# Hybrid encoder block on eight cores: all u tiles ahead of pooling, state tables moved to GpSimd

## The chip, the cores and the metric

The program runs on all eight cores of one Trainium2 chip. The time is device microseconds of the slowest core. The 512 positions are cut in eight: each core owns 64 output rows and reads every weight itself, so no core waits for another, and every core streams the same 177 MB of weights from HBM.

## The reference, cut to what matters

One layer, float32 throughout, width 2048, 512 positions:

```python
h = rms_norm(x, norm_mix)
proj = h @ w_in                        # u = proj[:, :1024], v = proj[:, 1024:]
# u: 64 groups of 16 channels, each drives a complex diagonal state of 64
lam_bar = exp(lam * step);  b_bar = (lam_bar - 1) / lam * b
states[t] = lam_bar * states[t-1] + b_bar @ u[t]
y = Re(c @ states) + d_skip * u
g = gelu(y);  y_ssm = g * sigmoid(g @ w_glu + b_glu)
# v: trailing means over 2/4/8/16 positions minus the token, then a linear map per group
y_pool = (pooled @ w_pool + b_pool) * pool_scale
x = x + concat([y_ssm, y_pool]) @ w_out
h = rms_norm(x, norm_ffn)
x = x + (silu(h @ w_gate) * (h @ w_up)) @ w_down      # D_FF = 5632
out = rms_norm(x, norm_final)
```

## The kernel before

All weights come as 169 tiles of 128x2048 floats (1 MiB each) in one order, the stream (`tile_stream`, L58), which TensorE also uses them in. Before: 8 v tiles, then the 8 u tiles with the pooling tile and the eight out tiles of the pooled half (out 8 to 15) mixed in between them, then 4 glu tiles, out 0 to 7, and 132 tiles of gate, up and down. This document counts the tiles of the stream from 0.

SyncE issues every load in that order, and a load waits until the tile that had its slot before has been used (`load(n)`, L364 to L413; `w_used` counts used tiles). The slots are in `RAW_SLOT`: while the u tiles run, most of SBUF holds the transposed x, so only a few slots turn; the others open when the u tiles, and then the state rounds, are over. From tile 40 on the slots take turns in a cycle of 20, and the first seven of that cycle wait for the last state round (`wait_emptied(sp, LAST_C)`, and for the last gelu).

The u tiles need float32 accuracy from a faster format: each is split in a high and a low part. ScalarE makes `w_hi` (L463) and `H_hi` of x (L466), VectorE makes `w_lo` (L799) and `H_lo` (L806), and TensorE runs three products for each of 16 groups of a tile (L1385 to L1387). ScalarE squares x for the norm (L479), GpSimd adds the squares (`add_squares`, L746), and VectorE turns the sums into the factor of each token.

Each core computes the state in front of its own 64 rows from a table of powers of `lam_bar`, and its own rows by a scan. The 32 pairs of groups go in four rounds. A round needs a power table `lam` (`lam_table`, 24 instructions of three kinds, L663, L664, L675; L = the levels 1, 2, 4 up to 64 powers), transposed on TensorE as `lamTr` and `lamTi` (L1287) and copied out by ScalarE into `lamT`; a phase table `ph` (`phase_table`, L685 to L696); `bu` (b times u, L1308); `Z` (state in front, L1321). VectorE then runs `rot`, `front`, `own` (with a 1/0 table `rho_t`, L1065), and TensorE `C` (L1330), whose result becomes y. `lam` is one buffer: GpSimd begins the table of round r when `lamTi` of round r-1 has been transposed, and round r's `lamTr` waits on TensorE for that table.

The small jobs of TensorE stand at places written out by hand: `place(n, s, job)` puts a job behind group s of tile n. Each engine's order is written out by hand too.

Before, VectorE makes the powers and table 0 (`powers_and_table`, `last_of_table`), then phase tables of rounds 0 and 1 in one piece; GpSimd folds c with the factor of b (`output_products`, `output_blocks`), adds squares, and makes tables 1 to 3 and the phase tables of rounds 2 and 3.

## Time and profile before

| | us |
|---|---|
| three timed runs, median (lowest to highest) | 706.99 (706.71 to 715.65) |
| profiled execution, its own time | 705.1 |
| span of its slowest core (first to last instruction) | 703.5 |
| spans of the eight cores | 695.9 to 703.5 |
| busy: TensorE / VectorE / ScalarE / GpSimd | 497.9 / 189.5 / 78.6 / 116.8 |
| mean DMA rate over the span | 265 GB/s |

The profile is of core 0. In its rows PE is TensorE, PEld its weight load, DVE VectorE, ACT ScalarE, POOL GpSimd, SPq SyncE issuing DMAs. Times are us from the start of the span. A TensorE row may be merged from several matmuls, and one 512-column float32 matmul counts as more than one record.

### The profile page before, as it was taken

What the parts mean: (1) busy time and instruction counts of PE and PEld (TensorE: products, weight loads), DVE (VectorE), ACT (ScalarE), POOL (GpSimd) and SP (SyncE); (2) the same over time, 40 slices, a digit from 0 to 9 for tenths busy, and PEclk for the clock granted to TensorE, in tenths of its full rate; (3) what the DMA queues carried; (4) which work ended last, traced back from release to release, by engine and by line L of the source; (5) the groups of instructions that cost most, each with busy time, mean ns of one, the idle gap of its engine ahead of it and who ended that gap; (6) DMA issues with size and microseconds to landing.
All of it is one profiled execution on the core that took longest, in us unless ns stands there. A gap on an engine that the chain in (4) does not pass through costs nothing.

```text
span 703.5 us, 8119 instructions; the slowest of 8 cores (695.9 to 703.5 us)
## 1 busy us (share of the span) xinstructions
PE 497.9 (71%) x3080; PEld 296.8 (42%) x3080; DVE 189.5 (27%) x365; ACT 78.6 (11%) x126; POOL 116.8 (17%) x149
## 2 busy tenths in 40 slices
PE   3930997789996870699998566666666565666664
PEld 1310766377785760336553324233333333242321
DVE  4699383305767388110000000000000000000001
ACT  1160142220211210101000000000000000000002
POOL 0272028500698830000000000000000000000000
PEclk9985898899898585588888999999999999999997
DMA  8994187700558530799999999999999999999991
GB/s 257 333 342 172 37 252 250 234 5 11 170 191 295 174 120 0 218 331 339 342 347 336 342 326 352 338 338 342 336 337 346 335 346 334 347 341 334 339 343 79
DMA packets 26117, 186.63 MB, mean 265 GB/s; under 512 B 2912, under 2 KB 2912, under 8 KB 3808
## 3 DMA queue, kind: packets, MB, share of 16 engines
q1 hardware_dynamic: 26080, 186.12, 78.8%
q8 instruction: 25, 0.41, 0.3%
q14 instruction: 12, 0.10, 0.1%
HBM read 185.58 MB, written 0.52 MB: 265 GB/s over the span
## 4 chain that ended last, share of the span: by engine, by line
SPq 40%; PE 24%; DVE 16%; DMA 12%; issue 4%; ACT 3%; DVEq 0%; ACTq 0%
SPq L413 39%; DMA raw<-weights 12%; PE ps L1263 7%; PE ps L1385 4%; PE ps L1387 3%; PE ps L1386 3%; PE ps L1308 2%; DVE powers L786 2%; DVE hT L786 2%; DVE ZZ L786 1%; PE ps L1396 1%; DVE ZZ L1072 1%; DVE lam L663 1%; DVE hA L786 1%; DVE ZT L786 1%
## 5 line engine op out<-in xcount | busy, mean ns | idle before, releaser
L1263 PE MATMUL ps<-raw,H 128*64 128x256 f32 x1408 | 174.7, 396 | 72.8 <-DMA raw<-weights 72.8
L1263 PEld LDWEIGHTS ps<-raw,H 128*64 128x64 f32 x1408 | 111.8, 141 | 138.3 <-issue 105.1
L1263 PE MATMUL ps<-raw,F 128*64 128x512 f32 x352 | 88.5, 627 | 39.3 <-DMA raw<-weights 39.1
L1163 DVE SCALAR_TENSOR_TENSOR fr<-ps,fin,sl 128x256 f32<-128x256 f32 x11 | 5.3, 484 | 345.6 <-PE ps L1263 345.6
L1385 PE MATMUL ps<-w_hi,H_hi 128*128 128x512 f32 x128 | 56.8, 443 | 36.6 <-DVE H_lo L806 26.6
L771 POOL TENSOR_TENSOR gres<-res_row,gfin 128x512 f32<-128x512 f32 x1 | 1.3, 1270 | 442.0 <-DVE res_row L1244 442.0
L1263 PEld LDWEIGHTS ps<-raw,F 128*64 128x64 f32 x352 | 26.3, 141 | 90.0 <-issue 89.6
L1387 PE MATMUL ps<-w_hi,H_lo 128*128 128x512 f32 x128 | 53.9, 421 | 0.0
L1386 PE MATMUL ps<-w_lo,H_hi 128*128 128x512 f32 x128 | 53.8, 420 | 0.0
L1385 PEld LDWEIGHTS ps<-w_hi,H_hi 128*128 128x128 f32 x128 | 26.3, 205 | 46.0 <-issue 40.5
L1396 PE MATMUL ps<-raw,xg 128*80 128x512 f32 x64 | 30.4, 635 | 12.0 <-DMA raw<-weights 12.0
L1387 PEld LDWEIGHTS ps<-w_hi,H_lo 128*128 128x128 f32 x128 | 26.4, 206 | 6.1
L1386 PEld LDWEIGHTS ps<-w_lo,H_hi 128*128 128x128 f32 x128 | 26.5, 207 | 4.8
L746 POOL TENSOR_TENSOR sqsum<-sqsum,sqb 128x512 f32<-128x512 f32 x15 | 20.4, 1361 | 47.4 <-ACT sqb L479 45.8
L675 POOL TENSOR_TENSOR lam<-lam,lam_tmp_pool 128x512 f32<-128x512 f32 (+5 forms) x24 | 26.0, 1083 | 3.4
L1308 PE MATMUL ps<-u_ownT,bb 32*128 32x64 f32 x128 | 23.4, 338 | 3.5 <-ACT lamT L525 1.5
L1308 PEld LDWEIGHTS ps<-u_ownT,bb 32*128 32x128 f32 x128 | 21.1, 246 | 7.9 <-issue 7.9
L579 ACT COPY F<-ps 128x256 f32<-128x256 f32 x11 | 4.1, 372 | 180.6 <-PE ps L1270 180.6
L572 ACT ACTIVATE sl<-ps,fin 128x256 f32<-128x256 f32 x11 | 5.2, 473 | 162.8 <-PE ps L1263 162.8
L1396 PEld LDWEIGHTS ps<-raw,xg 128*80 128x80 f32 x64 | 10.0, 161 | 30.8 <-issue 30.8
L799 DVE TENSOR_TENSOR w_lo<-raw,w_hi 128x2048 fp32r<-128x2048 f32 x7 | 16.1, 2295 | 24.3 <-ACT w_hi L463 24.3
L806 DVE SCALAR_TENSOR_TENSOR H_lo<-xs,consts,H_hi 128x512 fp32r<-128x512 f32 x16 | 16.0, 1052 | 17.9 <-ACT sqb L479 17.7
(179 smaller groups left out, 440.1 us busy)
## 6 DMA issues: line engine op xcount, KB each, us to landing
raw<-weights SPq DMA_DIRECT2D x169, 1024.0 KB, 32.9
xs<-xT SPq DMA_DIRECT2D x4, 1024.0 KB, 18.8
bb<-blocks SPq DMA_DIRECT2D x1, 1536.0 KB, 7.8
xn<-x_near SPq DMA_DIRECT2D x1, 640.0 KB, 5.8
c_in<-c_in SPq DMA_DIRECT2D x1, 512.0 KB, 24.2
res_row<-x_own SPq DMA_DIRECT2D x1, 512.0 KB, 13.1
gfin<-norm_final SPq DMA_DIRECT2D x2, 256.0 KB, 28.0
out_rows<-res_row SPq DMA_DIRECT2D x2, 256.0 KB, 2.2
```

What stands on the lines that cost most here:

```text
L413: sp.dma_start(raw[slot][:, :], weights[n]).then_inc(raw_full[slot], 16)
L675: last = eng.tensor_tensor(dst, dst, t, add)
L746: nc.gpsimd.tensor_tensor(sqsum[:, :], sqsum[:, :], sqb[(k - 1) % len(sqb)][:, :], add) \
L786: step(nc.vector.tensor_tensor(o, a, b, op))
L799: nc.vector.tensor_tensor(w_lo[RAW_SLOT[n]][:, :], raw[RAW_SLOT[n]][:, :], w_hi[HI_SLOT[n]][:, :].bitcast(f32), sub).then_inc(lo_dve, 1)
L806: nc.vector.scalar_tensor_tensor(out=H_lo[:, k, :], in0=xs[:, k, :], scalar=gain[:, k:k + 1], in1=H_hi[:, k, :].bitcast(f32), op0=mult, op ...
L1263: ins = mm(ps[OWN * h:OWN * h + OWN, bank, at_:at_ + n], stationary, moving[:, n * h:n * h + n], start=first, stop=last)
L1308: ins = mm(ps[:, 6 + c, OWN * k:OWN * k + OWN], bb[rows, o + P * n:o + P * n + P], u_ownT[rows, n, :], start=True, stop=True)
L1385: mm(o, H_hi[:, kt, ts_], hi[:, cols], start=kt == 0, stop=False)
L1386: mm(o, H_hi[:, kt, ts_], lo[:, cols], start=False, stop=False)
L1387: ins = mm(o, H_lo[:, kt, ts_], hi[:, cols], start=False, stop=kt == KT - 1)
L1396: ins = mm(ps[0:VT, 4 + a, :], xg[:, kt, :], raw[RAW_SLOT[n]][:, NW * s:NW * s + NW], start=kt == 0, stop=kt == KT - 1)
```

## The change

It changes the stream and nearly every hand-written order ahead of the glu tiles:

- Stream: 8 v, 8 u, pool, out 8 to 15, 4 glu, out 0 to 7, then as before. So u tiles are 8 to 15, pool is 16, out 8 to 15 are 17 to 24.
- Slots: the load of tile 30 waits for tile 17, that of tile 31 for the last `lamTi`, 33 and 34 for the last `Z`, 41 for the last `front`, 44 and 45 for the last `C`, 46 for the last gelu. x_own is loaded ahead of tile 42. Many small buffers move.
- GpSimd makes the powers (`power_chain`, new) and table 0, and no longer adds squares. VectorE adds them, and makes the phase tables of rounds 0 and 1 one after the other.
- ScalarE makes the bulk of `rho_t`.
- The pooling matrix, the pooling map and out 8 to 15 stand behind the last u tile; `pmx` stands behind `front` of round 2 on VectorE.
- glu, sigmoid and the gating product go in two halves, and out 8 to 15 add into the same banks as out 0 to 7.

```diff
-    t = [("v", half, kq) for half in range(2) for kq in range(4)]
-    t += [("u", 0, 0), ("pool", 0, 0), ("u", 0, 1)] + [("out", kt, 0) for kt in (8, 9, 10)]
-    t += [("u", 0, 2)] + [("out", kt, 0) for kt in range(11, 16)] + [("u", 0, 3)]
-    t += [("u", 1, kq) for kq in range(4)]
+    t = [(kind, half, kq) for kind in ("v", "u") for half in range(2) for kq in range(4)]
+    t += [("pool", 0, 0)] + [("out", kt, 0) for kt in range(8, 16)]
...
+RAW_SLOT = [0, 1, 2, 3, 4, 0, 1, 2, 3, 4, 0, 1, 2, 0, 1, 6, 10, 2, 7, 11, 0, 8, 12, 1, 6, 9, 13, 14, 15,
+            10, 2, 16, 7, 20, 3, 11, 0, 8, 12, 1, 6, 18, 9, 13, 17, 19, 5, 14, 15]
...
+FREED_BY = {31: "table", 33: "Z", 34: "Z", 41: "front", 44: "C", 45: "C", 46: "gelu"}
+X_OWN_AT, GFIN_AT = 42, 46
...
+        place(9, 5, ("lamTr", 0))
+        place(9, 9, ("lamTi", 0))
+        place(11, 7, ("rstd", 0))
+        place(12, 4, ("ut", 0))
+        place(12, 6, ("Z", 0))
+        place_bu(0, (12, 7), (12, 8), (12, 9), (12, 10))
+        place(12, 15, ("lamTr", 1))
+        place(13, 2, ("lamTi", 1))
...
+        place(13, 15, ("lamTr", 2))
+        place(14, 4, ("lamTi", 2))
...
+        place(15, 15, ("pmat", 0), ("Z", 2))
+        place(16, 3, ("lamTr", 3), ("jpool", 0), ("lamTi", 3))
+        place_bu(3, (16, 3), (16, 3), (16, 3), (16, 3))
+        place(16, 3, ("Z", 3))
+        place(21, 3, ("C", 2))
+        place(26, 3, ("C", 3))
...
+        def power_chain(eng, step, settle):
+
+            for i in range(8):
+                step(eng.tensor_tensor(pw[:, i + 1], pw[:, i],
+                                       pw[:, i, :, 0, :].unsqueeze(2).to_broadcast([P, 2, 2, 32]), mult))
+                step(eng.tensor_tensor(ptmp[:, :, :, :], pw[:, i, :, ::-1, :], pws[:, i], mult))
+                settle()
+                step(eng.tensor_tensor(pw[:, i + 1], pw[:, i + 1], ptmp[:, :, :, :], add))
+                settle()
+                step(eng.tensor_scalar(pws[:, i + 1, :, 0, :], pw[:, i + 1, :, 1, :], -1.0, None, mult))
+                step(eng.tensor_copy(pws[:, i + 1, :, 1, :], pw[:, i + 1, :, 1, :]))
+                settle()
...
             gp.wait_ge(factor_rdy, 1)
+            power_chain(nc.gpsimd, step, settle)
+            gp.wait_ge(powers_rdy, 1)
+            lam_table(nc.gpsimd, step, settle, lam_tmp, 0)
...
             output_products(nc.gpsimd, step, settle)
-            add_squares(1, 4)
...
+            add_squares(13, KT)
+            dve.wait_ge(powers_rdy, 1)
+            phase_table(nc.vector, step, settle, ph_tmp[0], 0, RK)
             token_mean()
             token_rstd()
+            phase_table(nc.vector, step, settle, ph_tmp[0], RK, RK)
+            dve.wait_ge(ph_rdy, 2)
 
             wait_tile(dve, LAST_FRONT)
             nc.vector.memset(U[0:OWN, U_INDEX[3], :], 0.0).then_inc(u_cleared, 1)
-            lo(U_TILES[5])
+            lo(n[4])
```

What GpSimd does first, before the change: the products with c (`cfo`, `cft`), then sums of squares.

```order
L707 TENSOR_TENSOR cfo<-c_in,par 128x512
L708 TENSOR_TENSOR cft<-c_in,par 128x512
L709 TENSOR_TENSOR cfo<-c_in,par 128x512
L711 TENSOR_TENSOR cfo<-cfo,cft 128x512
L713 TENSOR_TENSOR cft<-c_in,par 128x512
L715 TENSOR_TENSOR cfo<-cfo,cft 128x512
L717 TENSOR_SCALAR cfo<-cfo 128x512
L752 MEMSET cft 128x1
L746 TENSOR_TENSOR sqsum<-sqsum,sqb_103 128x512
```

And now, ahead of the same products: the last of eight equal steps of the power chain, its last copy, and the beginning of table 0.

```order
L699 TENSOR_TENSOR powers<-powers 128x128
L701 TENSOR_TENSOR power_tmp<-powers,powers_signed 128x128
L703 TENSOR_TENSOR powers<-powers,power_tmp 128x128
L705 TENSOR_SCALAR powers_signed<-powers 128x2x32
L706 COPY powers_signed<-powers 128x2x32
L708 COPY power_tmp<-powers 128x64
L681 MEMSET lam 128x8
L682 MEMSET lam 128x8
L692 TENSOR_TENSOR lam<-lam,powers 128x16
L693 TENSOR_TENSOR lam_tmp<-lam,powers_signed 128x16
```

Forty-one instructions of the power chain and the 24 of table 0 now stand ahead of GpSimd's first product with c, and TensorE waits for them inside its second u tile (`place(9, 5, ("lamTr", 0))`).

ScalarE around the end of the fourth u tile, before the change (`w_hi_43` there is that of the fifth u tile and already made; `stok` is the root, `U` the u rows copied out):

```order
L463 CAST w_hi_43<-raw_47 128x2048
L517 ACTIVATE stok<-vtok 128x4
L501 ACTIVATE U<-ps,rtok 128x512 x3
L501 ACTIVATE U_own<-ps,rtok 64x512
L501 ACTIVATE U<-ps,rtok 64x512
L532 COPY u_ownT<-ps 128x256
L463 CAST w_hi_44<-raw_45 128x2048
```

And now:

```order
L516 ACTIVATE U<-ps,rtok 128x512 x3
L516 ACTIVATE U_own<-ps,rtok 64x512
L516 ACTIVATE U<-ps,rtok 64x512
L472 CAST w_hi_43<-raw_47 128x2048
L547 COPY u_ownT<-ps 128x256
L472 CAST w_hi_44<-raw_45 128x2048
```

The high part of the fifth u tile (tile 12) has moved behind the five copies of u.

TensorE behind the last u tile, before the change (`SS,cf` is C of round 1, `U_own` ut, `u_ownT,bb` bu, `U,lamT` Z, `g_f` the first two glu tiles):

```order
L1330 MATMUL ps<-SS,cf 32x64 x16
L1293 MATMUL ps<-consts,U_own 128x64 x4
L1308 MATMUL ps<-u_ownT,bb 128x64 x16
L1321 MATMUL ps<-U,lamT 64x64 x32
L1263 MATMUL ps<-raw_55,g_f 64x256 x8
L1263 MATMUL ps<-raw_47,g_f 64x256 x8
L1287 MATMUL ps<-consts,lam 128x128 x16
L1308 MATMUL ps<-u_ownT,bb 128x64 x16
L1321 MATMUL ps<-U,lamT 64x64 x32
```

And now (`consts,v_sb` is the pooling matrix, `raw_55,PL` tile 16, `pm_sb` the turning of the pooling result, `raw_47,pmx` tile 17, the first out tile):

```order
L1294 MATMUL ps<-consts,U_own 128x64 x4
L1309 MATMUL ps<-u_ownT,bb 128x64 x16
L1339 MATMUL ps<-consts,v_sb 128x64 x8
L1324 MATMUL ps<-U,lamT 64x64 x32
L1412 MATMUL ps<-raw_55,PL 64x256 x8
L1288 MATMUL ps<-consts,lam 128x128 x8
L1271 MATMUL ps<-consts,pm_sb 128x128 x4
L1288 MATMUL ps<-consts,lam 128x128 x8
L1309 MATMUL ps<-u_ownT,bb 128x64 x16
L1324 MATMUL ps<-U,lamT 64x64 x32
L1263 MATMUL ps<-raw_47,pmx 64x512 x4
```

The pooling work has moved behind bu of round 2, the two glu tiles are gone from here, and the first out tile stands behind the whole of round 3's bu and Z.

## Rows read from the trace of the kernel before

**Rows 1.** Page, part 2: what the DMA moved in 40 slices of 17.6 us.

```profile
GB/s 257 333 342 172 37 252 250 234 5 11 170 191 295 174 120 0 218 331 339 342 347 336 342 326 352 338 338 342 336 337 346 335 346 334 347 341 334 339 343 79
```

**Rows 2.** Waits of the DMA queue: us in total, times, longest us.

```profile
SPq L371 <- PE ps L1387: 136.3, 6, 41.7
SPq L364 <- DVE y_sb L1096: 35.1, 1, 35.1
```

**Rows 3.** Timeline of SP, 282 to 300: start, us, engine, line, operation, count.

```profile
283.79 7.14 SPq L413 DMA_DIRECT2D raw<-weights  x9
```

**Rows 4.** Windows: stretch, length, PE PEld DVE ACT POOL busy (records), PEclk, DMA share, GB/s.

```profile
284.00:684.80 400.80, 283.37 (x1862) 148.72 (x1862) 10.42 (x23) 16.13 (x33) 0.00 (x0) 0.95 0.99 336
```

**Rows 5.** Chain of waits, in order of time: start, us, what. Its last transfer.

```profile
649.28 35.32 DMA raw<-weights
```

**Rows 6.** Timelines of PE and POOL: v's last matmuls, first u tile, GpSimd's first product.

```profile
41.42 1.02 PE L1396 MATMUL ps<-raw,xg 128*80 128x512 f32 x2
68.99 0.76 PE L1385 MATMUL ps<-w_hi,H_hi 128*128 128x512 f32 x1 [26.55 <-DVE H_lo L806]
31.38 1.06 POOL L707 TENSOR_TENSOR cfo<-c_in,par 128x512 f32<-128x512 f32 x1 [30.68 <-DVE par L967]
```

**Rows 7.** Windows around the last four u tiles, 21, 22, 23 and 24.

```profile
152.30:173.90 21.60, 21.42 (x153) 16.52 (x154) 8.39 (x11) 4.60 (x6) 0.00 (x0) 0.92 0.00 1
173.80:196.80 23.00, 23.00 (x162) 18.39 (x161) 15.64 (x24) 3.95 (x5) 15.05 (x21) 0.85 0.48 138
196.70:208.90 12.20, 12.16 (x58) 9.92 (x57) 9.59 (x10) 2.99 (x3) 10.98 (x15) 1.00 0.70 258
208.70:221.60 12.90, 12.85 (x89) 10.13 (x87) 11.34 (x20) 0.00 (x0) 11.13 (x19) 1.00 0.74 247
```

**Rows 8.** Timeline of PE: eight transposes, C of round 1, two glu tiles.

```profile
248.07 1.09 PE L1287 MATMUL ps<-consts,lam 128*128 128x128 f32 x8
226.24 1.11 PE L1330 MATMUL ps<-SS,cf 128*32 128x64 f32 x32 [4.68 <-DVE y_sb L1096]
243.86 4.28 PE L1263 MATMUL ps<-raw,g_f 128*64 128x256 f32 x32
```

**Rows 9.** Timeline of POOL: a level of 128 elements and the start of the next.

```profile
225.74 0.41 POOL L663 TENSOR_TENSOR lam<-lam,powers 128x128 f32<-128x128 f32 x1
...
227.25 0.62 POOL L663 TENSOR_TENSOR lam<-lam,powers 128x256 f32<-128x256 f32 x1
```

**Rows 10.** Windows: tables 1, 2, 3; products with c and three sums; VectorE's phase tables.

```profile
106.60:127.80 21.20, 18.08 (x68) 12.38 (x70) 5.52 (x5) 4.12 (x7) 18.91 (x28) 0.84 0.66 211
179.80:206.30 26.50, 26.50 (x168) 20.79 (x166) 18.27 (x16) 4.78 (x4) 24.12 (x28) 0.87 0.49 162
218.20:240.10 21.90, 13.78 (x87) 12.05 (x85) 8.44 (x11) 6.21 (x11) 19.61 (x29) 0.65 0.76 257
31.30:48.90 17.60, 10.73 (x25) 3.37 (x23) 16.55 (x28) 7.97 (x14) 16.19 (x14) 0.95 0.99 336
90.20:100.40 10.20, 10.20 (x55) 8.13 (x55) 8.81 (x20) 5.36 (x10) 0.03 (x1) 1.00 0.80 241
```

**Rows 11.** Timelines of POOL and DVE: sums of squares; two instructions that overlap at 107.

```profile
40.54 4.15 POOL L746 TENSOR_TENSOR sqsum<-sqsum,sqb 128x512 f32<-128x512 f32 x3
107.28 2.27 POOL L664 TENSOR_TENSOR lam_tmp_pool<-lam,powers_signed 128x16 f32<-128x16 f32 x1
107.16 2.31 DVE L799 TENSOR_TENSOR w_lo<-raw,w_hi 128x2048 fp32r<-128x2048 f32 x1
109.70 0.25 POOL L675 TENSOR_TENSOR lam<-lam,lam_tmp_pool 128x16 f32<-128x16 f32 x1
```

**Rows 12.** Timelines of ACT and DVE: u rows out, high part, low part.

```profile
151.54 1.84 ACT L501 ACTIVATE U<-ps,rtok 128x512 f32<-128x512 f32 x3 [4.49 <-DVE U L1206]
157.93 1.91 ACT L463 CAST w_hi<-raw 128x2048 fp32r<-128x2048 f32 x1
159.94 2.29 DVE L799 TENSOR_TENSOR w_lo<-raw,w_hi 128x2048 fp32r<-128x2048 f32 x1 [8.50 <-ACT w_hi L463]
```

**Rows 13.** Window behind the last u tile, to the end of Z of round 3.

```profile
221.60:262.90 41.30, 29.79 (x280) 26.02 (x280) 25.50 (x39) 8.36 (x15) 26.91 (x39) 0.67 0.52 179
```

More of the change, by code:

```diff
@@ L137, in emit @@
         [R_H + 8 * KB * i for i in range(8)] + [R_HI, R_HI + 8 * KB] + \
-        [R_X + 8 * KB * i for i in (2, 6, 7, 8)]
+        [R_X + 8 * KB * i for i in (4, 6, 7, 8, 5)]
     hi_at = [R_HI, R_HI + 8 * KB]
@@ L348, in emit @@
         turn = {}
-        for first, kinds in ((1, ("Z", "C", "jglu", "jres")),
-                             (0, ("vr", "pmat", "jpool", "rstd", "lamTr", "lamTi", "ut", "bu", "rms"))):
+        for first, kinds in ((0, ("Z", "C", "jglu", "jres")),
+                             (0, ("vr", "rstd", "lamTr", "lamTi", "ut", "bu", "rms"))):
             for n, j in enumerate(j for j in aux_order if j[0] in kinds):
@@ L407, in load @@
                     wait_tile(sp, AT["u", 1, 3])
-                if slot in SSM_SLOTS and FIRST_SSM - 2 <= n < FIRST_SSM - 2 + len(SSM_SLOTS):
-                    if slot == 5:
-                        sp.wait_ge(g_rdy, ROUNDS)
-                    else:
-                        wait_emptied(sp, LAST_C)
+                freed = FREED_BY.get(n)
+                if freed == "table":
+                    wait_aux(sp, ("lamTi", ROUNDS - 1))
+                elif freed == "Z":
+                    wait_aux(sp, ("Z", ROUNDS - 1))
+                elif freed == "front":
+                    sp.wait_ge(front_done, ROUNDS)
+                elif freed == "C":
+                    wait_emptied(sp, LAST_C)
+                elif freed == "gelu":
+                    sp.wait_ge(g_rdy, ROUNDS)
                 sp.dma_start(raw[slot][:, :], weights[n]).then_inc(raw_full[slot], 16)
@@ L827, in _, with add_squares @@
             LN2_LO = math.log(2.0) - LN2_HI
+            def add_squares(first, end):
+                for k in range(first, end):
+                    dve.wait_ge(squared, k + 1)
+                    if k > 1:
+                        dve.wait_ge(sq_added, k - 1)
+                    nc.vector.tensor_tensor(sqsum[:, :], sqsum[:, :], sqb[(k - 1) % len(sqb)][:, :], add) \
+                        .then_inc(sq_added, 1)
             def exp_parts(src, two_n, f, em1):
@@ L1191, in _ @@
-            x_lo(4, 8)
-            lo(U_TILES[1])
-            small_dve("pmx", 0)
-            phase_table(nc.vector, step, settle, ph_tmp[0], 0, 2 * RK)
-            dve.wait_ge(ph_rdy, 1)
-            x_lo(8, 12)
-            lo(U_TILES[2])
-            x_lo(12, 16)
-            lo(U_TILES[3])
-            small_dve("part", 0)
-            lo(U_TILES[4])
+            x_lo(0, 4)
+            add_squares(1, 3)
+            for k in range(4):
+                cols = slice(NW * k, NW * k + NW)
+                dve.wait_ge(*((hi_part, k + 1) if k < 3 else (hi_done, 1)))
+                nc.vector.tensor_tensor(w_lo[RAW_SLOT[n[0]]][:, cols], raw[RAW_SLOT[n[0]]][:, cols],
+                                        w_hi[HI_SLOT[n[0]]][:, cols].bitcast(f32), sub) \
+                    .then_inc(lo_part if k < 3 else lo_dve, 1)
@@ L1223, in _ @@
             small_dve("front", 2)
+            small_dve("pmx", 0)
             small_dve("own", 2)
```

374 lines of the change are left out of this document (166 added, 208 removed).

## The prediction

> **What bounds the kernel now.** I read the DMA row first. From the eighteenth slice (299 us) to the last but one it stands at 326 to 352 GB/s; before, it falls to 37, 5, 11 and 0 [rows 1]. The end is a stream of weights, and the question is when that stream stops being held up and how much is left of it then. The DMA queue's own waits say who holds it: TensorE's u tiles, 136.3 us in all, and once 35.1 us for the banks that the last round's y frees [rows 2]. The queue's timeline shows the moment: nine loads, tiles 40 to 48, go out together from 283.79 on [rows 3]. From there the window has a DMA share of 0.99 with TensorE busy 283 of 401 us [rows 4], and in the chain of waits the last transfer ends at 684.6 [rows 5]; a tail of 18.9 us is left.
>
> That gives a ruler. At 283.8 tiles 0 to 39 had landed; 129 tiles and the 0.5 MiB of gfin were left and took 684.6 - 283.8 = 400.8 us, 3.095 us per MiB. After the change the load that starts the unbroken stream is, as I argue below, that of tile 30, which waits for tile 17, the first out tile. At that moment, S, there are 139 tiles, x_own and gfin left, 140 MiB, 433.3 us. So the new span is S + 433.3 + 18.9, and it equals the old one for S = 684.6 - 433.3 = 251.3. Everything hangs on S.
>
> **Up to the powers.** The v tiles end at 42.4 in both. Before, TensorE then idles 26.55 us, since VectorE makes powers and table 0 ahead of any low part [rows 6]. Now VectorE is free, and the first u tile starts behind the v tiles, at 42.5. At full clock a u tile takes 12.2 us less the 1.1 of eight transposes, so 11.0 [rows 7, 8]. Tile 8 ends at 53.5, six of tile 9's sixteen groups take 4.1: at 57.6 TensorE meets the wait for table 0.
>
> GpSimd starts when the factor of b is there, at 31.3 [rows 6]. The trace shows no power step on GpSimd. Its three products have the size of a table level of 227.25 - 225.74 = 1.51 us [rows 9]; the two instructions of 64 elements I take at 0.35 each: 2.2 a step, 17.8 for eight, 0.3 for the last copy. From below the chain costs 12 us (eight levels, the small ones free), from above 25 (40 instructions at the 0.62 of the next size). I take 18.1, as the products are nearly that row.
>
> A table took 21.2, 26.5 and 21.9 us while VectorE was busy 5.5, 18.3 and 8.4 us [rows 10]. A line through these is 18.9 plus 0.41 per us of VectorE work. In the stretch of powers and table 0 VectorE has some 20 us: three w_lo of 2.3 [rows 12], and about nineteen instructions of a quarter of that size, 0.7 each, low parts of x and sums of squares. That adds 8.2. Table 0 is ready at 31.3 + 18.1 + 18.9 + 8.2 = 76.5, and TensorE has stalled 19 us.
>
> **What GpSimd and VectorE cost each other.** The row behind the slope: an instruction of 16 elements on GpSimd takes 2.27 us while a w_lo of 2.31 us runs, and its neighbour of the same size 0.25 [rows 11]. The Trainium skill (SBUF — State Buffer, Who interferes with whom) says that a VectorE instruction with two inputs in SBUF and a GpSimd instruction that reads SBUF take one read port in turn, each for the whole of the instruction. Rows 11 agree with it. By that rule alone the slope would be near 1; it is the rival on the slow side below.
>
> **From table 0 to tile 12.** Tile 9 still needs ten groups (6.9), two sets of transposes (2.2) and about 2 for the low clock behind the stall: 87.6. Tile 10 ends at 98.6; tile 11, with the small sums of squares in it, at 110.7. TensorE isn't last here. The last quarter of x stands on ScalarE behind lamTr of round 0, and the cast of tile 11 waits for tile 9 (87.6), so VectorE's last low parts and sums are done at about 100. Then comes what is new on its path, two phase tables ahead of U's clearing. In one piece they took 10.2 us with GpSimd idle [rows 10]; apart I take 6.9 each, as the fixed cost of their 18 instructions doubles. The first runs beside GpSimd's table 1, which begins after the products with c, 76.5 + 17.6 - 4.2 = 89.9 [rows 10, 11], and lasts 18.9 + 0.41 x 25, to about 119; I take 13 for it, between 6.9 undisturbed and 20 (18 instructions that each wait for one of 1.06, [rows 6]). Token factors 2, the second table 9.5, half of it beside table 1: 124.5. Only now U is cleared (0.7), ScalarE copies u (five copies, 3.1), makes tile 12's high part (1.9), VectorE its low part (2.3), handoffs 0.5 [rows 12]. Tile 12 starts at R = 133.0, and TensorE has idled 22 us where the parts used to be ready ahead.
>
> **The middle tiles.** Tile 12 has the jobs of old tile 21, 21.6 us, tile 13 those of old 22, 23.0 [rows 7]. Table 2 can begin when lamTi of round 1 is through, 179.8 - 173.8 = 6.0 into tile 13, and I give it the 26.5 that it had, plus 1 [rows 7, 10]: R + 55.1. But lamTr of round 2 stands right behind tile 13, at R + 44.6. Before, nearly a whole tile more lay between and hid the table; now TensorE stands still for 10 us. Tile 14 costs as old 24, 12.9, with one more set of transposes and a low clock behind the stall 16.7; tile 15 11.5 [rows 7]. The u tiles end at R + 83.3 = 216.3, against 221.6.
>
> **From the last u tile to S.** The old stretch to the end of Z of round 3 was 41.3 us [rows 13]. C no longer waits there, -4.7 -1.1, and two glu tiles leave, -4.3 [rows 8]. Pooling matrix, map and turning come: +5.1, of it 2.1 for the map (as one of those glu tiles), the rest at low clock; no row has it, and I bound it by 3 and 9. VectorE's pmx, two instructions behind front of round 2, is ready some 10 us sooner and hidden. So Z of round 3 ends 36.3 after the last u tile, tile 17 takes 2.5: S = 216.3 + 38.8 = 255.1.
>
> Behind S nothing holds the stream: out and glu tiles free a slot every 2.1 us [rows 8], the DMA needs 3.1. The load of tile 44, bound to the last C, would matter only from 684.6 - 125.5 x 3.095 = 296.2 on, and C comes some 20 us after S. The halves of glu, rho_t on ScalarE and the later x_own lie under the full stream and count for nothing; without that cover they are 2 us or so. In the queue, bb now waits for the folded c (90) and is needed at 145: hidden.
>
> The sum: 255.1 - 251.3 = +3.8 us on the profiled execution, whose own time of 705.1 lies 1.9 below the median of 706.99. Prediction: 706.99 + 3.8 = 710.8, so 711 us.
>
> **Rivals.** *GpSimd hardly disturbed.* If a table takes 18.9 whatever VectorE does, table 0 is ready at 68.3, the phase tables take 6.9 each, tile 12 starts near 114 and table 2 costs 7.6 less: S = 228.6, 22.7 below 251.3, 684 us. For it: few large VectorE instructions in the first stretch. Against: all three windows [rows 10]. Chance 0.12.
>
> *GpSimd held through most of VectorE's work.* At a slope of 0.7 table 0 is ready at 82.3, table 1 and the phase tables stretch each other, tile 12 starts at 142 and table 2 takes 5.4 more: S = 269.5, 725 us; at slope 1, as by the port rule, some 739. It costs time from S = 251.3 on and passes 2% at S = 265.4. For it: rows 11, and a GpSimd that now works through nearly all of the front. Against: 0.41 comes from the same kinds of instruction. Chance 0.14.
>
> *The stream is held elsewhere.* The change means to free the loads of tiles 30 to 43 ahead of the last C. If one of the later loads holds the queue all the same, as x_own behind out 15 or tile 44 behind C, it must be 25 us later than I have it to cost anything, and the time stays near 707. Chance 0.03.
>
> My forecast keeps 0.71. Its own range is S from 243 to 264, 699 to 720; with part of both rivals, eight in ten give 692 to 725. A measurement of this kernel tells about 2% from no change, below 692.9 or above 721.1: faster 0.12, same 0.74, slower 0.14.
>
> **What would show it.** In the changed profile: a TensorE gap in its second u tile released by GpSimd's lam, to 76; a gap of some 20 us behind the fourth u tile, ended by VectorE's w_lo, with phase instructions ahead of U's memset; a gap of 10 us behind the sixth, lam again; u tiles ending near 216; the DMA full from about 255. Wrong would be table 0 ready before 70 or after 84, tile 12 starting before 122, or a DMA that is full from another load than tile 30's.

## The result and the profile after

The changed kernel takes 714.22 us (median of four runs, 713.79 to 715.28), the kernel before 706.71 in the same comparison (median of 705.21, 706.71 and 706.99; a fourth run, of 715.65, was in the chip's slower state, and such runs are left out of every median here and below). The ratio is 1.0119, interval 1.0098 to 1.0139: slower by 7.5 us between the medians, 8.4 by the ratio, where 3.8 were forecast.

The spans of the eight cores come first (core, span, granted TensorE clock). Of the profiled execution after:

```profile
core 0: 708.0 us, clock 0.888
core 1: 712.4 us, clock 0.887
core 2: 711.8 us, clock 0.884
core 3: 708.1 us, clock 0.881
core 4: 710.6 us, clock 0.885
core 5: 705.3 us, clock 0.889
core 6: 712.1 us, clock 0.878
core 7: 709.1 us, clock 0.885
```

And of the one before:

```profile
core 0: 703.5 us, clock 0.898
core 1: 698.4 us, clock 0.901
core 2: 703.5 us, clock 0.902
core 3: 700.3 us, clock 0.900
core 4: 703.4 us, clock 0.908
core 5: 698.4 us, clock 0.898
core 6: 700.2 us, clock 0.900
core 7: 695.9 us, clock 0.905
```

The mean goes from 700.4 to 709.7. The core that all rows of before come from, core 0, is one of the two slowest of its eight (703.5, with core 2). That will turn out to be the point.

The page after, part 2 (granted clock in tenths and what the DMA moved, 40 slices of 17.8 us):

```profile
PEclk9997698598897678788888889999999999999998
...
GB/s 252 343 339 158 0 148 59 0 1 179 177 111 280 142 140 328 343 304 346 344 345 344 334 323 348 343 341 344 316 348 339 343 342 330 340 338 345 342 336 47
```

The full stream now begins in the sixteenth slice (267 us), two slices sooner than before [rows 1], as the change means it to. But it has more left to carry. The timeline of SP, first on core 1, then on core 6, at the issue of the load of tile 30 (start, us, engine, line, operation, count):

```profile
256.24 5.56 SPq L423 DMA_DIRECT2D raw<-weights  x7
```

```profile
258.04 0.81 SPq L423 DMA_DIRECT2D raw<-weights  x2
```

So S, the ruler's start, is 256.2 and 258.0 there; the issue times in the trace give 253.6 to 258.0 on the eight cores, 255.9 on the mean. The timeline of PE on core 1 shows where it comes from (start, us, engine, line, operation, tiles, shapes, count, idle before and its releaser):

```profile
79.67 1.94 PE L1288 MATMUL ps<-consts,lam 128*128 128x128 f32 x8 [22.50 <-POOL lam L718]
...
136.31 0.77 PE L1389 MATMUL ps<-w_hi,H_hi 128*128 128x512 f32 x1 [22.90 <-DVE w_lo L832]
...
188.17 1.94 PE L1288 MATMUL ps<-consts,lam 128*128 128x128 f32 x8 [6.49 <-POOL lam L718]
...
217.29 1.07 PE L1294 MATMUL ps<-consts,U_own 64*128 64x64 f32 x8 [1.04 <-ACT U_own L516]
...
227.85 3.67 PE L1339 MATMUL ps<-consts,v_sb 80*128 80x64 f32 x16
...
249.91 3.68 PE L1324 MATMUL ps<-U,lamT 128*64 128x64 f32 x64
253.38 4.05 PE L1263 MATMUL ps<-raw,pmx 128*64 128x512 f32 x14
```

The single gap of 26.55 us [rows 6] has become three gaps of 22.5, 22.9 and 6.5, at the three forecast places, with the forecast releasers. The pooling work stands behind the last u tile, and tile 17 (`raw,pmx`) closes the row. The windows of GpSimd's power chain and of tables 0, 1 and 2 on the same core (stretch, length, busy PE, PEld, DVE, ACT, POOL with records, PEclk, DMA share, GB/s):

```profile
31.50:59.10 27.60, 25.49 (x90) 15.61 (x88) 17.95 (x22) 19.94 (x31) 23.63 (x41) 1.00 1.01 341
59.20:79.50 20.30, 0.00 (x0) 0.00 (x0) 4.00 (x4) 0.00 (x0) 17.98 (x26) 0.53 0.12 44
93.30:116.40 23.10, 20.11 (x93) 16.48 (x91) 20.93 (x26) 1.66 (x3) 20.80 (x26) 1.00 0.38 139
162.70:188.00 25.30, 18.98 (x135) 14.70 (x133) 23.25 (x31) 2.89 (x3) 22.68 (x26) 0.84 0.56 181
```

Beside table 1, VectorE makes its first phase table; beside nothing, its second. Their first and last instructions in the timeline of DVE:

```profile
102.21 0.07 DVE L728 MEMSET ph<- 128x8 f32 x1
...
118.18 0.69 DVE L739 TENSOR_TENSOR ph<-ph,ph_tmp_dve 128x512 f32<-128x512 f32 x1
...
120.75 0.07 DVE L728 MEMSET ph<- 128x8 f32 x1
...
127.05 0.69 DVE L739 TENSOR_TENSOR ph<-ph,ph_tmp_dve 128x512 f32<-128x512 f32 x1
128.04 0.48 DVE L1201 MEMSET U<- 64x512 f32 x1 [0.30 <-DVE ph L739]
```

The same 20 instructions take 118.87 - 102.21 = 16.7 us beside GpSimd and 127.74 - 120.75 = 7.0 alone. Contention goes both ways: table 1, against the 18.9 of the prediction's line, pays 4.2 us to VectorE, and the phase table beside it 9.7 to GpSimd. Only behind both is U cleared.

### The profile page after: what moved, and what is told of

The parts are those of the page before. It is cut to its first block, busy times and chain, and to the rows that moved or that the text cites. A ratio compares the mean times of both kernels' runs of the same rounds, so it can differ in the third digit from the quotient of the medians.

```text
span 712.4 us, 8171 instructions; the slowest of 8 cores (705.3 to 712.4 us)
## 1 busy us (share of the span) xinstructions
PE 507.0 (71%) x3080; PEld 301.1 (42%) x3080; DVE 170.9 (24%) x328; ACT 80.9 (11%) x132; POOL 139.3 (20%) x200
## 4 chain that ended last, share of the span: by engine, by line
SPq 49%; PE 17%; DMA 11%; POOL 9%; DVE 6%; issue 4%; ACT 2%; DVEq 0%; POOLq 0%; ACTq 0%
SPq L423 48%; DMA raw<-weights 11%; PE ps L1263 3%; PE ps L1309 3%; POOL lam L718 2%; PE ps L1389 2%; PE ps L1390 2%; PE ps L1391 2%; POOL lam_tmp L693 2%; POOL lam L692 2%; PE ps L1288 1%; PE ps L1400 1%; PE ps L1324 1%; DVE ph L739 1%; DVE ph L735 1%
## 5 line engine op out<-in xcount | busy, mean ns | idle before, releaser
L1263 PE MATMUL ps<-raw,H 128*64 128x256 f32 x1408 | 182.5, 407 | 80.2 <-DMA raw<-weights 80.1
L1263 PEld LDWEIGHTS ps<-raw,H 128*64 128x64 f32 x1408 | 115.5, 144 | 150.1 <-issue 117.1
L1389 PE MATMUL ps<-w_hi,H_hi 128*128 128x512 f32 x128 | 55.2, 431 | 23.1 <-DVE w_lo L832 22.9
L718 POOL TENSOR_TENSOR lam<-lam,lam_tmp 128x512 f32<-128x512 f32 (+5 forms) x32 | 31.5, 985 | 4.9 <-POOL lam_tmp L693 0.4
L1288 PE MATMUL ps<-consts,lam 128*128 128x128 f32 x64 | 10.2, 312 | 30.0 <-POOL lam L718 29.0
L693 POOL TENSOR_TENSOR lam_tmp<-lam,powers_signed 128x512 f32<-128x512 f32 (+5 forms) x32 | 26.9, 840 | 0.0
L692 POOL TENSOR_TENSOR lam<-lam,powers 128x512 f32<-128x512 f32 (+5 forms) x32 | 25.4, 794 | 4.6
L1400 PEld LDWEIGHTS ps<-raw,xg 128*80 128x80 f32 x64 | 10.1, 160 | 30.1 <-issue 30.1
```

What stands on the lines that cost most here:

```text
L692: step(eng.tensor_tensor(dst, lam[:, :, ks, src], one_bc(lp, i, 0, r, n)[:, :, ks, :], mult))
L693: step(eng.tensor_tensor(t, lam[:, ::-1, ks, src], power_bc(lps, i, r, n)[:, :, ks, :], mult))
L718: last = eng.tensor_tensor(dst, dst, t, add)
L1263: ins = mm(ps[OWN * h:OWN * h + OWN, bank, at_:at_ + n], stationary, moving[:, n * h:n * h + n], start=first, stop=last)
L1288: ins = nc.tensor.transpose(ps[:, 6 + k // 4, P * (k % 4):P * (k % 4) + P], lam[:, int(kind == "lamTi"), k, :], ident)
L1389: mm(o, H_hi[:, kt, ts_], hi[:, cols], start=kt == 0, stop=False)
```

## The experiments

Sixteen kernels ran, in four groups, each group on one chip. S is the issue of the load of tile 30 and, like the span, is given as the mean over the eight cores of the profiled execution. The time is the median. The ratio is to the kernel before in the same group; a dash marks kernels without one.

| kernel | S | span | span - S | time | ratio (95%) |
|---|---|---|---|---|---|
| the changed kernel, first comparison | 255.9 | 709.7 | 453.8 | 714.2 | 1.0119 (1.0098 to 1.0139) |
| e1_phases_late | 248.0 | 698.5 | 450.5 | 704.7 | 1.0012 (0.9990 to 1.0034) |
| e2_powers_vector | 248.0 | 697.9 | 449.9 | 703.0 | 0.9991 (0.9968 to 1.0015) |
| e3_narrow_adds | 250.8 | 701.7 | 450.9 | 705.5 | - |
| e4_out_before_z3 | 250.2 | 703.2 | 452.9 | 709.5 | 1.0085 (1.0059 to 1.0112) |
| e5_delay_30 | 270.6 | 722.0 | 451.4 | 728.1 | 1.0324 (1.0291 to 1.0357) |
| e6_both | 242.1 | 694.4 | 452.3 | 702.4 | 0.9911 (0.9867 to 0.9955) |
| e7_both_table2 | 243.4 | 696.7 | 453.3 | 702.8 | 0.9966 (0.9942 to 0.9990) |
| e8_changed_again | 256.9 | 707.9 | 451.0 | 715.3 | 1.0141 (1.0112 to 1.0169) |
| e9_chain_alone | 256.4 | 705.3 | 448.9 | 711.1 | - |
| e11_combined | 244.6 | 695.1 | 450.5 | 704.0 | - |
| e12_combined_out | 232.5 | 687.9 | 455.4 | 696.1 | - |
| e13_combined_out_again | 230.9 | 686.0 | 455.1 | 690.4 | 0.9779 (0.9754 to 0.9805) |
| e14_combined_hi | 222.9 | 678.2 | 455.3 | 683.9 | 0.9681 (0.9656 to 0.9706) |
| e15_changed_third | 255.1 | 705.2 | 450.2 | 711.4 | 1.0077 (1.0047 to 1.0107) |

e10 and e16 are the kernel before and stand apart, below.

### e5, the ruler by itself

```diff
+                if n == 30:
+                    wait_tile(sp, AT["out", 15, 0])
                 freed = FREED_BY.get(n)
```

> The changed kernel with one wait more: the load of tile 30 also waits for tile 24, the last out tile, which ends 15 us behind tile 17. All work ahead of it stays. It measures the ruler by itself. Theory (the end follows the issue of the load of tile 30 one to one): S goes up by 14 to 15 us and the time by 13 to 15, less up to 3 us that a full restart may win over the trickle by which the slots come free now (246 to 317 GB/s in the first 15 us on the changed kernel): 10 to 15 over the changed kernel of the same call. Rival (weights come early enough that 15 us of the stream are hidden, or the drain at the end has slack): under 7 us.

S went up by 270.6 - 256.9 = 13.7 us against e8 on the same chip, the time by 728.1 - 715.3 = 12.8, and span less S stayed at 451.4 against 451.0. The end hangs on this load one to one, within about a microsecond. The restart with all slots open won nothing over the trickle.

### e8, e9 and e15, the changed kernel again

> The changed kernel unedited, on the same chip as the others, as their measure. 1.008 to 1.014 of before; on the mean of the eight cores S 254 to 257 and span less S 450 to 455 us.

It came out as expected, with gaps of the same lengths. e9 adds one thing:

```diff
+            gp.wait_ge(ff_rdy, 2)
+            power_chain(nc.gpsimd, step, settle)
             gp.wait_ge(gf_full, 32)
```

> The changed kernel with one thing more: GpSimd makes the power chain a second time (the same values into the same places) once two blocks of the feed-forward stage are through, where VectorE works about 1% of the time and GpSimd has nothing else. It measures the chain by itself. In the changed kernel it took 27.6 to 28.1 us beside 19 us of VectorE work. Theory A (the chain is slow by itself; my 18.1 us was too low): 22 us or more. Theory B (the chain is 18 us or less and VectorE's work costs the rest, so about half a microsecond or more for each one of VectorE's): 14 to 19 us. The time should stay that of the changed kernel.

Two windows of it on core 0, the chain in its place and the chain repeated (columns as above):

```profile
31.20:58.80 27.60, 25.46 (x90) 15.61 (x88) 17.96 (x22) 19.88 (x31) 23.62 (x41) 1.00 1.00 340
342.80:361.40 18.60, 12.02 (x66) 5.01 (x66) 0.00 (x0) 0.37 (x1) 14.97 (x41) 1.00 0.99 337
```

With 41 instructions in both, the chain takes 18.6 us with VectorE idle and 27.6 beside 17.96 us of VectorE work. TensorE's clock and the DMA rate are the same in both. That is theory B: the estimate of 18.1 was near, and VectorE's work costs 9.0, or 0.50 us for each of its own.

ScalarE and TensorE were busier in the first window too, and could be the cause instead. The changed kernel's own trace settles that. Core 1, the window of the first of the eight steps of the chain (columns as above), then two single instructions of VectorE and GpSimd:

```profile
31.50:33.80 2.30, 2.30 (x6) 0.75 (x5) 0.00 (x0) 2.30 (x5) 1.85 (x5) 1.00 1.03 381
```

```profile
48.83 2.31 DVE L832 TENSOR_TENSOR w_lo<-raw,w_hi 128x2048 fp32r<-128x2048 f32 x1 [0.56 <-ACT w_hi L472]
49.06 2.17 POOL L706 COPY powers_signed<-powers 128x64 f32<-128x64 f32 x1
```

The first step takes 2.3 us with TensorE and ScalarE busy throughout and VectorE idle, an eighth of the chain alone. The same copy that takes 0.24 us in the repeated chain takes 2.17 beside a `w_lo` of 2.31, and both end at 51.1 to 51.2.

> The changed kernel unedited, a third time, with the trace of the one before on the same chip: ratio 1.009 to 1.015; S on the mean of the cores 255.5 to 257, span less S 449 to 454.

The ratio of 1.0077 lies a little under what was expected, S at 255.1 too.

### e3, less work on VectorE

This kernel leaves out most of the sums of squares, so its results are wrong; the instructions and waits are the same in number.

```diff
-                    nc.vector.tensor_tensor(sqsum[:, :], sqsum[:, :], sqb[(k - 1) % len(sqb)][:, :], add) \
+                    nc.vector.tensor_tensor(sqsum[:, 0:4], sqsum[:, 0:4], sqb[(k - 1) % len(sqb)][:, 0:4], add) \
```

> Leaves out most of the sums of squares: VectorE adds only 4 of 512 columns of each square, so the token roots are those of wrong means; same number of instructions and waits. It takes some 9 us of VectorE's work away beside GpSimd's power chain, table 0 and table 1. Theory (GpSimd loses 0.4 us for each us that VectorE works with two inputs): powers and table 0 together (48.2 us on the changed kernel, 32.1 to 80.3) shrink by 2 to 4 us. Theory of the one port (1 us for each): by 5 to 9 us. Theory of no contention (the power chain is slow by itself, 3.5 us a step): by less than 1 us.

The chain and table 0 on core 0:

```profile
31.50:55.90 24.40, 24.23 (x86) 14.89 (x85) 13.51 (x20) 17.33 (x28) 20.39 (x41) 1.00 1.00 337
56.00:76.60 20.60, 1.16 (x6) 0.62 (x4) 4.63 (x5) 2.44 (x4) 18.28 (x26) 0.62 0.28 99
```

Together 45.1 us against 48.0: 2.9 less, in the range of the 0.4 theory. Yet the edit took less work away than the 9 us that the expectation counts on: in these two windows VectorE is busy 18.14 us against 21.95, so 2.9 us came back for 3.8, or 0.76 for each. Measured from the chain alone, the chain pays 5.8 us for 13.51 of VectorE, 0.43 for each. So e3 does not decide between the two prices; e9 does, for the chain.

### e1, the phase tables later

```diff
             add_squares(13, KT)
             dve.wait_ge(powers_rdy, 1)
-            phase_table(nc.vector, step, settle, ph_tmp[0], 0, RK)
             token_mean()
             token_rstd()
-            phase_table(nc.vector, step, settle, ph_tmp[0], RK, RK)
...
             lo(n[4])
+            phase_table(nc.vector, step, settle, ph_tmp[0], 0, RK)
             small_dve("skip", 0)
...
             small_dve("front", 0)
+            phase_table(nc.vector, step, settle, ph_tmp[0], RK, RK)
             small_dve("own", 0)
```

> One part of the changed kernel undone: VectorE takes the mean and root of the tokens straight behind the sums of squares, and the phase tables of rounds 0 and 1 stand behind the low part of tile 12 and behind front of round 0. Theory (the stall behind the fourth u tile is the phase tables' price, and the end follows S, the issue of the load of tile 30, one to one): the gap of 22.9 us shrinks to 7 to 10 (copies of u, high and low part of tile 12), S falls from 254 to 258 on the eight cores by 8 to 14 us, the last in the table wait of round 2 giving 2 to 5 us back, and the time falls by the same: 700 to 706 us, against 714.2. Rival A (other work is late behind the fourth u tile anyway, GpSimd's table 1 above all): the gap moves to lamTr of round 1 or to bu, S falls by under 4, time 710 to 714. Rival B (the end does not hang on S but on how fast the memory gives the weights once it is loaded): S falls but the time stays within 3 us of 714.

Two rows of PE's timeline on core 1:

```profile
122.06 0.76 PE L1390 MATMUL ps<-w_hi,H_hi 128*128 128x512 f32 x1 [8.50 <-DVE w_lo L832]
...
179.97 1.94 PE L1289 MATMUL ps<-consts,lam 128*128 128x128 f32 x8 [15.40 <-DVE ZT L1010]
```

The gap fell from 22.9 to 8.5, as forecast, and 9 of the 14 us came back behind the sixth u tile. I had expected the table there; the releaser is VectorE's `rot` of round 1 (`ZT`), ahead of which the moved phase table now stands. Net, S fell by 8 us against the first comparison's 255.9, the lower edge of what was expected.

### e2, the powers back on VectorE

```diff
             gp.wait_ge(factor_rdy, 1)
-            power_chain(nc.gpsimd, step, settle)
             gp.wait_ge(powers_rdy, 1)
...
             parameters_after_phase(near_root)
+            dve.wait_ge(factor_rdy, 1)
+            power_chain(nc.vector, step, settle)
```

> One part undone: the powers are made by VectorE again (ahead of the low parts), table 0 stays on GpSimd. Theory: GpSimd's power chain took 28.1 us on the changed kernel (32.1 to 60.2) where VectorE, left alone, needs 8 to 12; so GpSimd starts table 0 near 42 and has it near 62, the first u tile starts near 48 to 50 instead of 42, and the table wait inside the second u tile (23.0 us) is gone or under 3. Everything to the fourth u tile comes 14 to 18 us earlier, S by 10 to 18, time 697 to 705 us. Rival (VectorE is then the bound of the front: its chain of low parts, sums and phase tables starts 10 us later, and the gap behind the fourth u tile grows by what the first one lost): tile 12 starts at 130 or later, S falls by under 6, time 709 to 714.

Window of table 0 on core 0, and PE's start of tiles 8 and 12 there:

```profile
42.80:69.80 27.00, 17.68 (x66) 14.10 (x66) 25.86 (x24) 13.01 (x18) 24.68 (x26) 0.87 0.70 241
```

```profile
47.83 0.77 PE L1390 MATMUL ps<-w_hi,H_hi 128*128 128x512 f32 x1 [5.81 <-DVE w_lo L1174]
...
126.89 0.77 PE L1390 MATMUL ps<-w_hi,H_hi 128*128 128x512 f32 x1 [23.86 <-DVE w_lo L831]
```

VectorE takes some 11 us for what costs GpSimd 27.6, so table 0 begins at 42.8. It takes 27.0 us, not 20, since VectorE is now busy 25.86 of them: 0.31 for each. The waits ahead of tile 8 and for table 0 are 5.8 and 4.4 us instead of none and 23.0, tile 12 starts at 126.9 instead of 137, and S falls by 8. That is short of the 10 expected. Yet either edit, e1's (1.0012) or this one (0.9991), is by itself worth the whole loss.

### e4, the out tiles earlier

```diff
-        place(16, 3, ("lamTr", 3), ("jpool", 0), ("lamTi", 3))
-        place_bu(3, (16, 3), (16, 3), (16, 3), (16, 3))
-        place(16, 3, ("Z", 3))
+        place(16, 3, ("jpool", 0), ("lamTr", 3), ("lamTi", 3))
+        place(18, 3, ("bu part", 12))
+        place(18, 3, ("bu part", 13))
+        place(18, 3, ("bu part", 14))
+        place(18, 3, ("bu", 3))
+        place(20, 3, ("Z", 3))
```

> TensorE's order alone is changed, behind the last u tile: the first two out tiles run ahead of bu of round 3 and the next two ahead of Z of round 3, so tile 17 ends some 10 to 13 us earlier with everything ahead of it as before. Theory (the end follows the issue of the load of tile 30): S falls to 241 to 247; the loads of tiles 33 and 34 still wait for the last Z (near 258), which costs up to 6 us of an empty queue, so the time falls by 5 to 9 us, to 705 to 709. Rival A (the stream behind S is short of bandwidth or held elsewhere, so an earlier S gives nothing): time within 2 us of 714. Rival B (the last C slides by 4 us or more and holds the load of tile 44): a hole in the DMA row behind the fourteenth load, and a time above 712.

S came out at 250.2, some 6 us under the 255.1 to 256.9 of the unedited changed kernel, and not 10 to 13; the time of 709.5 lies just above the expected range. TensorE stood for `pmx`, which VectorE makes behind `front` of round 2; that is 3.4 us of what was missing. Tile 17's start on core 0:

```profile
250.02 1.87 PE L1266 MATMUL ps<-raw,pmx 128*64 128x512 f32 x4 [3.43 <-DVE pmx L1115]
```

Span less S is 452.9, 2 to 3 us above that of e1 to e3 on the same chip, which is the hole at the loads of tiles 33 and 34: on core 0 the load of tile 33 goes out at 267.3, 13.6 us behind S (2.6 in the changed kernel), and in the three us from 265.7 on the DMA moves 5 GB/s. The load of tile 44 goes out 3.5 us behind that of tile 43 (2.3 in the changed kernel) with no such hole, so rival B is out. The ratio of 1.0085 lies between that of the changed kernel and one. So the gain stayed small by the placing and by that hole, which the ruler doesn't count.

### e6, e7 and e11, both stalls away

e6 has the edits of e1 and e2.

> Both parts undone together: powers on VectorE, phase tables behind the low part of tile 12 and behind front of round 0. Theory: the gaps in the second u tile (22.9) and behind the fourth (22.9) are both gone but for 4 to 6 and 8.5; what is left of the gain is limited by table 2, which can only begin when lamTi of round 1 is through: a gap of 8 to 16 us behind the sixth u tile. The last u tile ends at 196 to 202 and S at 236 to 242 (8 to 12 below either part alone, 248.0 on the mean of the cores), the time 6 to 11 us below theirs, ratio to before 0.985 to 0.992. Rival (each saving ends in the same wait, so the second gives nothing): S at 246 or above and the same time as with one of them.

> As the one before, with the transposes of table 1 moved ahead of bu of round 0 (4 to 5 us more for GpSimd's table 2) and those of table 2 three steps of TensorE later. Theory (behind the sixth u tile it is table 2 that is late): its gap falls to 0 to 5 us, S by another 5 to 9, to 229 to 235 on the mean of the cores; ratio to before 0.975 to 0.985. Rival (VectorE's own chain, rot and front of round 0 and 1 and the phase table, is as late as the table): the gap moves to bu or Z of round 1 and S falls by under 3.

e7 has, beside them, and with bu and Z of round 1 three groups later and ScalarE's copies of table 1 sooner:

```diff
-        place_bu(0, (12, 7), (12, 8), (12, 9), (12, 10))
-        place(12, 15, ("lamTr", 1))
-        place(13, 2, ("lamTi", 1))
+        place(12, 7, ("lamTr", 1))
+        place(12, 11, ("lamTi", 1))
+        place_bu(0, (12, 15), (13, 0), (13, 1), (13, 2))
...
-        place(13, 15, ("lamTr", 2))
-        place(14, 4, ("lamTi", 2))
+        place(14, 2, ("lamTr", 2))
+        place(14, 6, ("lamTi", 2))
```

e6 gave both savings only in part: S 242.1, six us under either alone, where 8 to 12 were expected. The ratio of 0.9911 is at the edge. The wait for `lamTr` of round 2 in e6 (waits of PE on core 1; engine, line, releaser: us, times, longest):

```profile
PE ps L1290 <- DVE ZT L1009: 11.2, 1, 11.2
```

It is again `rot` of round 1. So e7, which hastened table 2, had the wrong engine: S did not fall (243.4), and its rival on VectorE's chain was right in the engine, though the gap, 10.3 us on core 0, now stood ahead of tile 14, at its `w_lo`. In e6 VectorE makes the moved phase table from 145.3 to 158.5 us beside GpSimd's table 2, while it had idled 9.7 us ahead of `rot` of round 0:

```profile
133.25 0.69 DVE L818 TENSOR_TENSOR ZZ<-ps,ph 128x512 f32<-128x512 f32 x1 [9.72 <-PE ps L1311]
...
145.33 0.07 DVE L728 MEMSET ph<- 128x8 f32 x1
...
156.90 1.58 DVE L739 TENSOR_TENSOR ph<-ph,ph_tmp_dve 128x512 f32<-128x512 f32 x1
```

e11 is e7 with that table in the idle stretch, and the low part of tile 14 ahead of `own` of round 0:

```diff
+            phase_table(nc.vector, step, settle, ph_tmp[0], RK, RK)
             small_dve("rot", 0)
             small_dve("front", 0)
-            phase_table(nc.vector, step, settle, ph_tmp[0], RK, RK)
+            lo(n[6])
             small_dve("own", 0)
-            lo(n[6])
```

> As e7_both_table2, with VectorE's phase table of round 1 moved from behind front of round 0 into the 8 to 10 us in which VectorE waits for bu of round 0, and the low part of tile 14 ahead of own of round 0. Theory (in e6 and e7 it is the phase table, 13 us between front and own of round 0, that holds bu of round 1 or the low part of tile 14): the gap behind the sixth u tile (10 to 12 us in e7) falls to 0 to 4, S on the mean of the cores from 243.4 to 231 to 237, ratio to before 0.975 to 0.987. Rival (GpSimd's table 2 or the low clock of TensorE takes the place): S at 240 or above, ratio 0.990 or above.

The long gap is gone, and S is not better: 244.6. In this trace cores 4 to 7 had a granted clock of 0.78 to 0.81 and the others 0.89; on cores 0 to 3 alone S is 242.6, against 239.4 in e6 and 243.7 in e7. TensorE's windows on core 0 (length, busy, granted clock, DMA share, GB/s):

```profile
112.40:131.00 18.60, 18.60 (x141) 0.90 0.00 1
131.00:150.00 19.00, 16.81 (x57) 0.64 0.55 166
150.00:170.00 20.00, 17.53 (x116) 0.66 0.00 1
```

There are two stalls of 1.7 and 2.9 us behind 131, each followed by `bu` groups. From 131 to 170 the granted clock is 0.64 to 0.66, for the most part the lower of its two levels, and tiles 12 and 13 end at 170.6 where e6 has 158.3. From the start of tile 12, at 112.4 in both, TensorE is busy 53.5 us at 0.73 in e11 and 45.9 at 0.85 in e6. So of the 12.3 us 4.7 are the two new stalls and 7.6 the lower clock: the rival's second half. That the stalls brought the clock down was not tried by itself. e7 has the first of the two as well, 0.55 behind it and 1.00 again from 150 to 160, where e11 has the second.

### e12, e13 and e14, a version that beats both

e12 is e11 with e4's idea done fully:

```diff
-        place(15, 15, ("pmat", 0), ("Z", 2))
-        place(16, 3, ("lamTr", 3), ("jpool", 0), ("lamTi", 3))
-        place_bu(3, (16, 3), (16, 3), (16, 3), (16, 3))
-        place(16, 3, ("Z", 3))
+        place(15, 15, ("pmat", 0))
+        place(16, 3, ("Z", 2), ("jpool", 0), ("lamTr", 3), ("lamTi", 3))
+        place(18, 3, ("bu part", 12), ("bu part", 13), ("bu part", 14), ("bu", 3))
+        place(20, 3, ("Z", 3))
...
-            small_dve("front", 2)
             small_dve("pmx", 0)
+            small_dve("front", 2)
```

> As e11, with TensorE's end of the front in another order: Z of round 2 behind the pool tile, the first two out tiles ahead of bu of round 3, two more ahead of its Z, and pmx ahead of front of round 2 on VectorE. In e4 tile 17 came only 6 us earlier, because pmx stood behind front of round 2 (gap of 3.4). Theory (the end follows S, less the hole while the loads of tiles 33 and 34 wait for the last Z): S 9 to 13 us below e11, the time 4 to 9 below it, ratio 0.965 to 0.98. Rival (the hole at the loads of tiles 33 and 34 eats all of it): the time within 2 us of e11.

> The kernel of e12_combined_out again, for its ratio to the kernel before. On the last chip S was 232.5 on the mean of the cores, 24 us below the changed kernel, and the time 696.1 against 711.1. By the ruler, less some 5 us for the hole at the loads of tiles 33 and 34, it is 15 to 18 us under the changed kernel and 8 to 11 under the one before: ratio 0.984 to 0.989. Rival (the time does not follow S where S is early): 0.992 or above.

S fell by 12 us and the time by 8; span less S rose from 450.5 to 455.4, the hole at tiles 33 and 34 (the load of tile 33 goes out 13.5 us behind S on core 0). e13 is the same kernel and gives its ratio, 0.9779, better than the 0.984 to 0.989 expected. e14 makes both parts of tile 12 sooner:

```diff
             small_act("root", 0)
-            small_act("u", 0)
             hi(n[4])
+            small_act("u", 0)
...
+            lo(n[4])
             wait_tile(dve, LAST_FRONT)
             nc.vector.memset(U[0:OWN, U_INDEX[3], :], 0.0).then_inc(u_cleared, 1)
-            lo(n[4])
```

> As e13, with the high and low part of tile 12 made ahead of the end of tile 11 (as before the change) and not behind the copies of u. Theory: the gap of 8.5 us behind the fourth u tile falls to 2 to 5, S by 3 to 6 and the time by as much: 2 to 6 us under e13. Rival (VectorE, whose phase table, rot and front follow, is the bound from there on): the gap falls and comes back at bu of round 0 and 1, the time within 2 us of e13.

PE's start of tile 12 on core 1:

```profile
105.79 0.47 PE L1391 MATMUL ps<-w_hi,H_hi 128*128 128x512 f32 x1 [2.73 <-ACT U L516]
```

The gap is 2.7 instead of 8.5, S 8 us lower and the time 6.5, both more than expected: 683.9 us, ratio 0.9681 (0.9656 to 0.9706). It is faster than the kernel before by 3.2% and keeps the change's stream, its slots and table 0 on GpSimd; the powers are back on VectorE.

### e10 and e16, the kernel before, for the ruler's zero

> The kernel before, unedited, for its trace on the chip that also gives the traces of the kernels below. On the first chip span less issue of the load of tile 40 was 418.5 us on the mean of eight cores, and span less issue of the load of tile 30 in the changed kernel 453.8 on its own chip: 35.3 for 10.5 MiB, where 3.095 us for each MiB gives 32.5. Theory A (the chips differ): here the two differ by 31.5 to 33.5. Theory B (behind an earlier S the stream is really slower, as its slots come free one by one): by 34.5 to 36.5.

> The kernel before on the same chip. Theory (the zero of the ruler was off because one core stood for eight): issue of the load of tile 40 at 280 to 282 on the mean of the cores, so a break-even S of 247.5 to 249.5, and span less that issue 30 to 33.5 us below the changed kernel's span less S. Rival (the stream behind the earlier S is slower by itself): 35 us or more below.

The issue of the load of tile 40, where the stream of the kernel before begins, was at 280.2 us on the mean of the cores in e10 and at 281.8 in e16, there on the mean of cores 0 to 3, since cores 4 and 5 came 7 and 14 us behind these. In the first comparison it is 282.1. Span less that issue is 418.3 there, 418.8 in e10 and 417.4 in e16. The changed kernel's span less S lies 35.5, 30.1 (e9) and 32.8 (e15) above it. The mean is 32.8, and the prediction's 10.5 MiB at 3.095 us are 32.5. e10 hit neither figure of its two theories. With e16 the three scatter around the ruler, and a slower stream behind the earlier S, 35 us or more, doesn't show in their mean; what moves it by 5 us from one pair of traces to the next is not known.

## Why the prediction came out at half the loss

**The step that failed** is "the new span is S + 433.3 + 18.9, and it equals the old one for S = 251.3". The sum for the new span came out right for the mean core: 255.1 + 452.2 = 707.3, and the mean span of the changed kernel over its four profiled executions is (709.7 + 707.9 + 705.3 + 705.2) / 4 = 707.0. What it was set against was wrong. The old span, 703.5, is that of core 0, a slowest core, and so is its 283.79 [rows 3]. On the mean of the cores the old load of tile 40 goes out at 280.2 to 282.1, and less 32.5 the break-even S is 247.7 to 249.6. By the mean spans it is 699.5 (of 700.4, 699.0 in e10 and 699.2 on cores 0 to 3 of e16) - 452.2 = 247.3, 4.0 under the 251.3. A sum that fits the mean core was compared with a slowest one of before. Typical with typical it is 707.3 - 699.5 = 7.8 us, against 7.5 measured in the first comparison and 5.5 to 10.1 over three. Slowest with slowest the same miss shows on the other side: the changed kernel's slowest core had 708.9 to 712.8 in four traces, the sum 707.3. That all of its rows came from core 0 and its sum still fits the mean core was seen only afterwards, and is in part luck (the third gap, below). Of core 0's 3.1 us above the mean, 1.7 are its later load of tile 40 and 1.4 a slower stream behind it; it is the later core of its pair (last section). In the first comparison's own two traces the mean span rose by 9.3 us: 26.2 less up to the load, 35.5 more behind it. Of the 5.5 over the forecast 1.7 are the zero point, 0.8 are S, and 3.0 lie behind S, in the scatter between traces just told.

**The ruler's slope** was right (e5), and so was the place: the load of tile 30 starts the unbroken stream in all traces of the changed kernel. Rival three is out.

**S** was forecast at 255.1, measured 255.1 to 256.9, a smaller part of the miss (1 us).

**The power chain**: 18.1, measured 18.6 alone. **Contention** in chain and table 0: 8.2, measured 9.0 (e9) and 20.3 - 18.9 = 1.4. Table 0 is ready at 79.5 instead of 76.5 and the first stall is 22.5 instead of 19. The slope of 0.41 was near on the chain but is no constant: 0.50 on the chain, 0.43 on it in e3, and over the 18.9 of a table, which is itself an extrapolation, 0.31 on table 0 in e2, 4.2 / 20.93 = 0.20 on table 1 and 6.4 / 23.25 = 0.28 on table 2. The first rival (no disturbance, 684 us) is out, and so is a price of one for one: a microsecond of VectorE cost GpSimd a fifth to a half. Taking turns is not out. The Trainium skill (SBUF — State Buffer, Who interferes with whom) has the engines take the port in turn for whole instructions. Rows 11 and the copy of 2.17 us agree with that. That the price over a stretch is below one all the same fits with VectorE waiting for GpSimd in its turn, as its phase table did (16.7 us against 7.0), but how the price comes about was not tried.

**The phase tables**: 13 and 9.5, measured 16.7 and 7.0, 23.7 against 22.5 together. Tile 12 starts at 136.3 instead of 133.0, 3 us of it from the late table 0; the gap of 22 is 22.9.

**The third gap**: 10, measured 6.5 on core 1 and 4.9 to 9.4 on the others. Table 2 took 25.3 and not 27.5. It made good the 3 us that were lost ahead: the u tiles end at 216.3 on core 1, as forecast. Two errors met there, and that step was right only in its sum, by luck.

**Last u tile to Z of round 3**: 36.3, measured 249.91 + 3.68 - 216.3 = 37.3.

What stays open is how far the changed kernel's cores spread. Its slowest core is 2.7 to 4.9 us above the mean, that of before 2.2 to 3.0, and I found only part of the reason (below).

## What to carry to other kernels

Compare like with like. The time is that of the slowest core, and a forecast of a few us must be made either for the mean core in both kernels or for the slowest in both; look at the spans of all cores before one core's rows become a zero point. When a stall goes, ask which engine has the next thing late: here the savings of e1 and e6 came back in part at the next wait of VectorE's chain, e7's saved nothing for the same reason, and e11's went into two new stalls and the granted clock. A table that an engine must make is cheapest where its neighbour waits (7.0 us for a phase table against 16.7).
